# Two operand splits moved in a fused decoder step: one inside a unit of up, one inside the plain groups of down

## What was changed

In the unit of up, the last low part (`split_lo(e, 3)`) stands behind step 5 and not behind step 6 of DVE's list. In the first plain group of down, the four tiles of f of the second group are split in iterations r = 2 (k = 0, 1) and r = 3 (k = 2, 3), on ACT and on DVE, and not one in each of r = 0 to 3.

```diff
@@ ACT
             for r in range(BRIDGE):
-                if r < KP:
-                    f_split(1, r)
+                if r in (2, 3):
+                    for k in (2 * r - 4, 2 * r - 3):
+                        f_split(1, k)
                 if r + 1 < BRIDGE:
                     for q in range(SLOTS):
                         hi_d(B_FFN + r + 1, q)
@@ DVE, split()
                 elif (par, j) == (1, 3):
                     split_lo(e, 2)
-                elif (par, j) == (1, 6):
+                elif (par, j) == (1, 5):
                     split_lo(e, 3)
@@ DVE
             for r in range(BRIDGE):
-                if r < KP:
-                    dve.wait_ge(f_hi, KP + r + 1)
-                    dve.tensor_tensor(fl[1][:, r, :], f_raw[:, r, :], f32(fh[1][:, r, :]), ALU.subtract).then_inc(f_lo, 1)
+                if r in (2, 3):
+                    for k in (2 * r - 4, 2 * r - 3):
+                        dve.wait_ge(f_hi, KP + k + 1)
+                        dve.tensor_tensor(fl[1][:, k, :], f_raw[:, k, :], f32(fh[1][:, k, :]), ALU.subtract).then_inc(f_lo, 1)
```

## What the kernel has to compute

```python
D_MODEL = 2048
FFN_HIDDEN = 5632
def layer_tail(x, ret_o, ret_gate, swa_o, w_out, ...):
    ...
    h = layer_norm(ALPHA * x + mixed @ w_out, ln_mix_g, ln_mix_b)
    f = (jax.nn.silu(h @ w_ffn_gate) * (h @ w_ffn_up)) @ w_ffn_down
    return layer_norm(ALPHA * h + f, ln_ffn_g, ln_ffn_b)
```

## Where the time went without the edit

| what | us |
|---|---|
| median of three runs (2634.82 to 2638.43) | 2635.9 |
| the profiled execution: its own time / its span | 2636.57 / 2635.0 |
| PE busy over the span | 2499.2 (95%) |
| DVE, ACT busy over the span | 1680.9 (64%), 951.1 (36%) |
| PE busy from 1158 to 2060 us (seven-product units of gate and up) | 879.47, 6535 matmuls |
| PE busy from 2059.5 to 2065.8 us (start of down) | 6.30, 48 matmuls |
| PE busy from 2085.1 to 2177.2 us (rest of the plain groups of down) | 91.86, 697 matmuls |
| DMA share from 2056 to 2060, 2068 to 2072, 2072 to 2076 us | 0.99, 1.41, 1.14 |

### Its profile

The page is one execution under the profiler, slowest core; times in us unless marked ns, Lnnn a source line. Parts: engine busy times, 40 slices in busy tenths (PEclk is TensorE's granted clock), DMA queues, the critical chain, the costliest instruction groups (busy, mean ns, idle before and its releaser), DMA issues.

```text
span 2635.0 us, 45325 instructions
## 1 busy us (share of the span) xinstructions
PE 2499.2 (95%) x18401; PEld 2415.4 (92%) x18401; DVE 1680.9 (64%) x2558; ACT 951.1 (36%) x1553; POOL 399.7 (15%) x426
## 2 busy tenths in 40 slices
PE   5999999999999997999999999999999799999995
PEld 5999999998878897999999999999999799999994
DVE  6334443444665456767777777777777448897887
ACT  4232222224443224434444443444444213333342
POOL 5102020213431174000000000000000110110000
PEclk9999999999999998999999999999999899999997
DMA  5324242432212223434434444433443774857523
GB/s 152 95 82 127 76 125 82 121 95 65 65 47 78 65 84 110 136 105 146 141 120 131 134 148 138 142 125 125 146 132 121 219 188 124 233 141 201 168 87 118
DMA packets 336480, 325.15 MB, mean 123 GB/s; under 512 B 12192, under 2 KB 311664, under 8 KB 334848
## 3 DMA queue, kind: packets, MB, share of 16 engines
q1 hardware_dynamic: 272144, 208.70, 26.3%
q0 software_dynamic: 63456, 108.84, 13.8%
q10 hardware_dynamic: 688, 4.85, 0.5%
HBM read 263.22 MB, written 59.57 MB: 123 GB/s over the span
## 4 chain that ended last, share of the span: by engine, by line
PE 80%; DVE 10%; ACT 4%; DMA 3%; issue 2%; POOL 1%; SPq 0%; ACTq 0%; DVEq 0%
PE G L711 19%; PE G L1139 17%; PE G L1189 13%; PE A L1139 11%; PE G L737 7%; PE G L723 4%; PE G L1106 2%; PE A L1106 2%; DMA draw<-in_w_ffn_down 2%; DVE ul L2049 2%; DVE t L2041 2%; ACT uh L1500 1%; DVE unit_raw L2041 1%; ACT lg L1353 1%; PE A L801 1%
## 5 line engine op out<-in xcount | busy, mean ns | idle before, releaser
L1669 DVE TENSOR_TENSOR wl<-raw,wh 128x512 fp32r<-128x512 f32 x200 | 163.9, 823 | 396.3 <-ACT wh L1214 396.0
L1189 PE MATMUL G<-opd,dwh 128*128 128x288 f32 x2016 | 406.4, 298 | 9.7 <-DVE dwl L2281 6.3
L1189 PEld LDWEIGHTS G<-opd,dwh 128*128 128x128 f32 x2016 | 325.9, 190 | 11.3 <-issue 6.8
L711 PE MATMUL G<-xh,wh 128*128 128x288 f32 (+1 forms) x1344 | 302.5, 306 | 1.5 <-POOL xl L2338 1.5
L1214 ACT CAST wh<-raw 128x512 fp32r<-128x512 f32 x232 | 143.4, 620 | 440.9 <-PE G L711 311.9
L1189 PE MATMUL G<-opd,dwl 128*128 128x288 f32 x1008 | 298.6, 296 | 0.0
L711 PE MATMUL G<-xl,wh 128*128 128x288 f32 (+1 forms) x1344 | 290.2, 297 | 0.0
L711 PE MATMUL G<-xh,wl 128*128 128x288 f32 (+1 forms) x1344 | 289.3, 296 | 0.0
L2049 DVE TENSOR_TENSOR ul<-unit_raw,uh 128x1024 fp32r<-128x1024 f32 x160 | 195.5, 1222 | 92.7 <-ACT uh L1500 90.2
L2049 DVE TENSOR_TENSOR ul<-t,uh 128x1024 fp32r<-128x1024 f32 x120 | 147.0, 1226 | 151.9 <-ACT uh L1500 151.1
L711 PEld LDWEIGHTS G<-xh,wh 128*128 128x128 f32 x1344 | 215.6, 189 | 20.5 <-issue 17.4
(11 more groups left out here) (320 smaller groups left out, 6179.6 us busy)
## 6 DMA issues: line engine op xcount, KB each, us to landing
raw<-in_w_in SPq DMA_DIRECT2D x168, 256.0 KB, 2.9
unit_raw<-in_w_ffn_gate SPq DMA_DIRECT2D x40, 1024.0 KB, 7.6
unit_raw<-in_w_ffn_up SPq DMA_DIRECT2D x40, 1024.0 KB, 7.6
op_dram<-stage POOLq DMA_DIRECT2D x54, 576.0 KB, 3.4
draw<-in_w_ffn_down SPq DMA_DIRECT2D x32, 640.0 KB, 6.3
opd<-op_dram POOLq DMA_DIRECT2D x28, 720.0 KB, 15.8
raw<-in_w_out SPq DMA_DIRECT2D x64, 256.0 KB, 2.7
draw<-in_w_ffn_down SPq DMA_DIRECT2D x32, 512.0 KB, 5.2
```

What stands on the lines that cost most here:

```text
L711: mm = pe.matmul(G[:, par, n, 0:nt], w[:, q, k, :], x[:, kk, t0 + n * nt:t0 + (n + 1) * nt], start=one, stop=(kk == KT - 1 and w is wl))
L1189: mm = pe.matmul(out, w[q % RING][:, k, :], x[:, hl, k, :], start=(j in (0, 1, 3, 5) and k == 0 and n == 0), stop=(k == hk - 1 and n == 2) ...
L1669: dve.tensor_tensor(to[:, q], of[:, q], f32(high[:, q]), ALU.subtract).then_inc(piece_lo, 1)
```

## Expected

PE was taken to bound the kernel at both places, busy except for the waits the change touches. 2635.9 less 19 us (up to gate) and 15 us (start of down) gave 2602 us, range 2597 to 2613.

## On the chip

Run time went down by 1.4%.

With the change the kernel takes 2600.9 us (median of four runs, 2599.8 to 2602.3) against 2637.2 us for the kernel before (2634.8 to 2639.6). The ratio is 0.9863, with a 95% interval from 0.9846 to 0.9880: 36 us or 1.4% faster.

A forecast was written before the change was run, and what follows sets the result against it.

The forecast's parts named there:

- That no work is added or removed, only places in the lists: Whole kernel: no work is added or removed; only places in the lists of DVE and ACT change.
- The chain behind the 18 waits of 1.16 us: Up to gate: PE waits for DVE's block sum, behind ACT's copy, behind the last low part; copy starts 1.15 us earlier.
- Its size, 19 us: Up to gate, 18 passes: of 20.8 us of PE waits, 0 to 0.2 us of each 1.16 stays; 19 us gained.
- The second wait, 13.94 us: Start of down: DVE is held until f returns from memory, PE stands 13.94 us; with the split later, adds follow PE.
- The half clock behind the wait, 2 us: Start of down, after the standstill: PE ran at clock 0.60, 26 matmuls in 5.4 us against 3.4; 2 us more.
- The allowance of 1 us for late weight pieces: Down: the DMA engines are full, so a weight piece may come late; 1 us allowed.
- The gain of this part: Start of down: the moved split of f gains 15 us, after the allowance for late weight pieces.
- The way to the other side: Earlier low part and late down weights make equally long new PE waits; 2637 us; within 0.2% had chance 0.03.

## Looking back

### Why the prediction was right

**The main cause**, shown by each part alone: the kernel was faster because two kinds of wait of TensorE went, 18 short ones (1.16 us each, one in each pass from up to gate) and one of 13.9 us at the start of down, and with the second the half clock that followed it. Moving the last low part of a unit of up in front of the step's other VectorE work took 22 us off (2638.6 to 2616.5 us); taking the split of f out of the first two iterations of down took 15.5 us off (to 2623.1 us); both together 36 us.

**That no work is added or removed, only places in the lists: right.** VectorE was busy 1680.9 and 1681.7 us, ScalarE 951.1 both times. TensorE's 2499.2 and 2499.3 us are alike in part by chance: in the plain groups of down its busy time fell by 2.2 us, since less of it ran at half clock, and ahead of both places it rose by 3.4 us.

**The chain behind the 18 waits of 1.16 us: right.** The prediction read it backwards: TensorE's product 6 waits for VectorE's block sum, and everything from there back to ScalarE's copy is late because the copy waits for the last low part. The block sum doesn't wait for the copy itself, but stands behind a low weight of VectorE, which waits for a high weight that ScalarE makes behind the copy. ScalarE's idle before the copy fell from 3.35 us to 2.15 us, and TensorE itself now ends it. With the low part made between step 6's low weight and the sum that follows it, ScalarE waited 2.21 us and the kernel took 2602.7 us, so the sum in front of the low part (1.1 us of VectorE) was what had made TensorE wait. The Trainium skill, in "PSUM — Partial Sum Buffer", section "Engine vs sequencer instructions", says that the queues of ScalarE and VectorE are strictly first in, first out; the traces agree. With only VectorE's half of the move at the start of down, VectorE stood 16.1 us at one weight piece, though the product that the next add in its list takes had been finished for some 14 us when that ended.

**Its size, 19 us: a little small.** The stretch from the first seven-product matmul to down fell from 924.0 to 903.3 us, 20.7 us. The step that was mis-sized is that each listed wait of 1.16 us was taken as the time lost. The profile counts a wait from the modelled end of the matmul before, 0.29 us after its start, while matmuls in a row start 0.13 us apart. From start to start each of the 18 steps was 1.45 us before, 1.32 more than 0.13, and after the change it is 0.25 in the pass at 1358 us, 0.12 more. That is 1.20 us a pass and 21.6 us in all. Two new waits (1.0 us by the profile, 0.8 us by their steps) take some of it back; with up's part alone there is none, with down's part alone one of 0.5 us.

**The second wait, 13.94 us: right, with its cause.** VectorE was held by f, whose split began 18.2 us after down did, when f was back from memory. With the split moved on both engines and nothing else changed, no wait of TensorE is left in the plain groups. With only VectorE's half of the move, TensorE still stood 12.1 us and the kernel took 2613.6 us in its one run: ScalarE too had to stop reaching for f, since the next weights stood behind it.

**The half clock behind the wait, 2 us: right.** The plain groups of down took 121.1 us before and 104.9 after, 16.2 us less. From start to start the standstill was 14.2 us in place of 0.13 (2065.55 to 2079.78), so 14.1 us is the wait and 2.1 the rest. Before, 26 matmuls ran in the 5.4 us behind the standstill at a granted clock of 0.60, a mixture of the engine's levels of 1.2 and 2.4 GHz; now 43 run there at 1.00.

**The allowance of 1 us for late weight pieces: not needed.** This term came out at nothing. Pieces did come late, and ScalarE waited up to 7.9 us for one; VectorE waited at most 1.3 us for ScalarE in turn. But between two sums it had 1.8 us to spare, so TensorE never stood. The gain of this part was 16.2 us in the traces, and 15.5 us in the medians with it alone, and not 15.

**The way to the other side** (waits as long as the old ones behind the full DMA queues, 2637 us) did not come about: no wait of TensorE is listed in the plain groups of down, though the DMA share was 1.07 and 1.23 in its first 11.7 us.

**The time is nearer than the gain, and that is luck.** The forecast was 2602 us, the measured median 2600.9. But the forecast gain was 34 us and the measured one 36; the forecast started from 2635.9 us, the median of the first three runs of the kernel before, which is 2637.2 over all four.

### What to carry to other kernels

When the profile says that the engine that matters waits for a sum, follow the chain back until an instruction that was ready much earlier but stands late in its engine's list, and move that one; moving it by a single instruction (1.1 us) was enough here, and going further gave nothing more. Where an in-order engine reaches for data that is still on its way from memory, everything behind it is held, so put that read where the data has landed in the trace, and check every engine that reads it: with the move made on VectorE alone 12.1 us of wait were left of 13.9. A listed wait of TensorE is a little less than what it costs; the time from one matmul's start to the next one's shows the cost. Two such moves add up when the waits lie in different stretches.

### What was not expected of the hardware

At the first unit of down, PE stands 3.41 us in every one of the six traces, and what follows differs. The windows view of after, and then of the kernel with up's part alone, over the standstill and the 6 us behind it (the clock is the third number from the end):

```profile
2143.00:2146.30 3.30, 0.00 (x0) 0.00 (x0) 3.30 (x6) 1.22 (x2) 2.98 (x4) 0.78 0.53 126
2146.30:2152.30 6.00, 5.95 (x27) 5.98 (x28) 3.00 (x6) 0.74 (x2) 0.00 (x0) 0.55 1.31 373
```

```profile
2156.90:2160.20 3.30, 0.00 (x0) 0.01 (x1) 3.30 (x6) 1.22 (x2) 2.97 (x4) 1.00 0.51 130
2160.20:2166.20 6.00, 5.98 (x33) 6.00 (x34) 3.65 (x7) 1.24 (x2) 0.00 (x0) 0.72 1.31 374
```

After the same standstill, behind the same work, the clock fell within it in four traces (0.78 to 0.90 over the gap, then 0.50 to 0.55, 25 to 27 matmuls in 6 us) and only behind it in two (1.00, then 0.72, 33 and 34 matmuls). At 0.133 us a matmul that is about 1 us of difference between executions with the same gap, and the next 12 us don't make it up: in the 18 us behind the gap the two kernels shown ran 117 and 124 matmuls. Why the clock falls sooner in some executions isn't shown. The Trainium skill, "TensorE: Matmul & The Clock Gate", section "What's actually happening", says that the clock is set by how busy the engine was recently; the traces agree that it falls after a standstill, and show that one of 3.4 us doesn't bring it down at the same moment each time.
